# The opening of a hybrid-encoder step: x tiles requested at once, normalised on VectorE, high passes of two weight tiles first

## The diff under test

All 9 tiles of x are requested at the start from ScalarE's queue: eight into the four buffers of the later `w_ada` slices, one into `Q`. A later `w_ada` slice is loaded only after both x tiles in its buffer were transposed. ScalarE makes the inverse root alone, and VectorE scales the rows. TensorE transposes two tiles ahead of each of the first four `w_ada` slices, and the last tile ahead of the fifth. The high half of `h` is written by ScalarE from `M`, scale and shift in one instruction; VectorE writes the full value into `M` after that and the low halves follow. The sample tile is scaled first instead of before the third group. TensorE takes the high-`h` passes of both first weight tiles for all groups, then the low-`h` passes; the four `w_ada` slices that stood behind the first and the second tile follow together.

```diff
-            xt, xn = Q[:, 0:2, 0:D], Q[:, 2:4, 0:D]
+            xt = [wada[:, t // 2, t % 2 * D:(t % 2 + 1) * D] for t in range(NPT)] + [Q[:, 3, 0:D]]
...
@@ SyncE
+                                if i == 0 and m < SLICES:
+                                    hold(sp, "in_xT", 2 * m + 2)
                                 sp.dma_start(wada[:, m % SLICES, :], ...)
@@ ScalarE
-                    act.dma_start(xt[:, 0], xp_dram[0:P, :]).then_inc(sem("x_in0"), 16)
+                    for t in range(NT):
+                        act.dma_start(xt[t], xp_dram[t * P:(t + 1) * P, :] if t < NPT else xs_dram).then_inc(sem(f"x_in{t}"), 16)
...
-                        if following is not None:
-                            act.wait_ge(sem("in_xn"), t + 1)
-                            act.dma_start(xt[:, 1 - s], following).then_inc(sem(f"x_in{1 - s}"), 16)
...
-                        act.activation(xn[:, s], xt[:, s], ACT.Copy, scale=stat[:, s, 2:3]).then_inc(sem("in_xn"), 1)
+                    for t in range(NT):
+                        act.wait_ge(sem(f"x_in{t}"), 16)
+                        link(act.activation(junk[:, :], xt[t], ACT.Square, accum_out=stat[:, t, 0:1]))
+                        link(act.activation(stat[:, t, 1:2], stat[:, t, 0:1], ACT.Ln, scale=1.0 / D, bias=eps[:, :]))
+                        act.activation(stat[:, t, 2:3], stat[:, t, 1:2], ACT.Exp, scale=-0.5).then_inc(sem("in_rstd"), 1)
...
+                    act.wait_ge(sem("ada_gain"), 1)
                     for g in range(NG):
                         for k in range(KD):
-                            act.wait_ge(sem("h_full"), g * KD + k + 1)
-                            act.activation(h[:, 0, k, piece(g)], M[:, k, piece(g)], ACT.Copy).then_inc(sem("h_hi"), 1)
+                            tok = slice(g * G, min((g + 1) * G, NP_))
+                            act.activation(h[:, 0, k, tok], M[:, k, tok], ACT.Identity, scale=scale1[:, k, 0:1],
+                                           bias=shift1[:, k, 0:1]).then_inc(sem("h_hi"), 1)
+                        if g == 1:
+                            act.wait_ge(sem("h_sample"), 2)
+                            act.activation(h[:, 0, :, NP_:], M[:, :, NP_:], ACT.Copy).then_inc(sem("h_sample_hi"), 1)
@@ VectorE
+                    def normalise(t):
+                        dve.wait_ge(sem("in_rstd"), t + 1)
+                        dve.tensor_scalar(xt[t], xt[t], stat[:, t, 2:3], None, ALU.mult).then_inc(sem("in_xn"), 1)
+                    normalise(0)
+                    for t in range(NT):
+                        if t + 1 < NT:
+                            normalise(t + 1)
                         keep_tile(t)
...                                          # parameter columns after the ninth tile, not the fourth
                     for g in range(NG):      # the sample tile's two steps now stand ahead of this loop
                         for k in range(KD):
+                            dve.wait_ge(sem("h_hi"), g * KD + k + 1)
                             prompt = M[:, k, g * G:min((g + 1) * G, NP_)]
                             dve.tensor_scalar(prompt, prompt, scale1[:, k, 0:1], shift1[:, k, 0:1], ...)
                         for k in range(KD // 2, KD):
                             low_part(dve, g, k, "h_lo_dve")
@@ TensorE
                     for k in range(KD):
-                        if k == 3:
+                        if 2 * k < NPT:
+                            to_channels(2 * k)
+                            to_channels(2 * k + 1)
+                        elif 2 * k == NPT:
+                            to_channels(NPT)
+                        if k == 5:           # the parameter rows' transposes
...
+                    def first_products():
+                        def part(s, g, j): ...   # pass j of weight tile s for group g, 8 matmuls
+                        for g in range(NG):
+                            pe.wait_ge(sem("h_hi"), (g + 1) * KD)
+                            if g == NG - 1:
+                                pe.wait_ge(sem("h_sample_hi"), 1)
+                            for s in range(2):
+                                pe.wait_ge(sem("ws_lo"), s + 3)
+                                part(s, g, 0)
+                                part(s, g, 2)
+                        for s in range(2):
+                            for g in range(NG):
+                                pe.wait_ge(sem("h_lo_pool"), (g + 1) * KD // 2)
+                                pe.wait_ge(sem("h_lo_dve"), (g + 1) * KD // 2)
+                                part(s, g, 1).then_inc(sem("ws_mm"), 1)
```

More of the change, by code:

```diff
@@ L310, in build_trunk @@
             tiny = sb(ctx, "lb_steps", [P, 8, H])
-            xt, xn = Q[:, 0:2, 0:D], Q[:, 2:4, 0:D]
+            assert NPT == 2 * SLICES and ROUND == 2 * D
+            xt = [wada[:, t // 2, t % 2 * D:(t % 2 + 1) * D] for t in range(NPT)] + [Q[:, 3, 0:D]]
             junk = sb(ctx, "squares", [P, D])
-            stat = sb(ctx, "stat", [P, 2, 4])
+            stat = sb(ctx, "stat", [P, NT, 4])
             pada = pb(ctx, "p_ada", [P, 512])
@@ L333, in low_part @@
             def low_part(eng, g, k, name):
-                eng.wait_ge(sem("h_hi"), g * KD + k + 1)
+                eng.wait_ge(sem("h_full"), g * KD + k + 1)
+                if g == NG - 1:
+                    eng.wait_ge(sem("h_sample_hi"), 1)
                 eng.tensor_tensor(h[:, 1, k, piece(g)], M[:, k, piece(g)], f32(h[:, 0, k, piece(g)]), ALU.subtract) \
@@ L348, in _ @@
                     ws.start(sp)
-                    give_slots(sp, ["in_xT", "in_pT"])
-                    start_at_one(sp, ["in_xn", "qfi_pfree0", "qfi_pfree1"])
+                    give_slots(sp, ["in_pT"])
+                    start_at_one(sp, ["qfi_pfree0", "qfi_pfree1"])
                     sp.sem_inc(sem("ada_done"), SLICES)
@@ L429, in _ @@
                     act.wait_ge(sem("consts"), 2)
-                    def norm(u, s, following):
-                        t = u * 2 + s
-                        if following is not None:
-                            act.wait_ge(sem("in_xn"), t + 1)
-                            act.dma_start(xt[:, 1 - s], following).then_inc(sem(f"x_in{1 - s}"), 16)
[L437 to L442, removed]
-                        act.activation(xn[:, s], xt[:, s], ACT.Copy, scale=stat[:, s, 2:3]).then_inc(sem("in_xn"), 1)
[L445 to L450, removed]
+                    link = Link(act, sem("in_norm"))
+                    for t in range(NT):
[3 more added lines that the diff above has]
+                        act.activation(stat[:, t, 2:3], stat[:, t, 1:2], ACT.Exp, scale=-0.5).then_inc(sem("in_rstd"), 1)
                     act.wait_ge(sem("lb_shifted"), 1)
@@ L506, in keep_tile @@
                     def keep_tile(t):
-                        dve.wait_ge(sem("in_xT"), t + 3)
+                        dve.wait_ge(sem("in_xT"), t + 1)
                         dve.tensor_copy(M[:, :, t * P:(t + 1) * P], pT[:, t % 2].rearrange("p a (k t) -> p (a k) t", t=P)) \
@@ L513, in keep_rows @@
                         dve.tensor_copy(arow[:, :], pada[:, :]).then_inc(sem("ada_rows"), 1)
-                    for t in range(4):
+                    def normalise(t):
[5 more added lines that the diff above has]
+                            normalise(t + 1)
                         keep_tile(t)
@@ L520, in _ @@
                             .then_inc(sem("cols"), 1)
-                    for t in range(4, NT):
-                        keep_tile(t)
                     dve.wait_ge(sem("cols"), 6)
@@ L553, in _ @@
                     sample = M[:, :, NP_:].rearrange("p k (b l) -> p k b l", l=LS)
+                    for n, (op, par) in enumerate(((ALU.mult, scale1), (ALU.add, shift1))):
+                        dve.tensor_tensor(sample, sample, par[:, :, 1:C].unsqueeze(3).to_broadcast([P, KD, NB, LS]), op) \
+                            .then_inc(sem("h_sample"), 1)
+                        dve.wait_ge(sem("h_sample"), n + 1)
                     for g in range(NG):
[L555 to L559, removed]
                         for k in range(KD):
+                            dve.wait_ge(sem("h_hi"), g * KD + k + 1)
                             prompt = M[:, k, g * G:min((g + 1) * G, NP_)]
@@ L564, in _ @@
                         for k in range(KD // 2, KD):
-                            dve.wait_ge(sem("h_full"), g * KD + k + 1)
                             low_part(dve, g, k, "h_lo_dve")
@@ L619, in _, with to_channels @@
                     pe.wait_ge(sem("cs"), 1)
-                    for k in range(KD):
-                        if k == 3:
+                    def to_channels(t):
+                        pe.wait_ge(sem("in_xn"), t + 1)
+                        pe.wait_ge(sem("in_pT"), t + 1)
+                        for k in range(KD):
+                            last = pe.transpose(pT[:, t % 2, k // 4, (k % 4) * P:(k % 4 + 1) * P], xt[t][:, k * P:(k + 1) * P],
```

(24 more changed lines are left out.)

## The computation

```python
def rmsnorm(x, g):
    xf = x.astype(jnp.float32)
    y = xf * lax.rsqrt(jnp.mean(xf * xf, axis=-1, keepdims=True) + EPS)
    return (y * g.astype(jnp.float32)).astype(x.dtype)

cs = jax.nn.silu(c)
ada = cs @ w_ada[l] + b_ada[l]
sh1, sc1, gt1, sh2, sc2, gt2 = jnp.split(ada[:, None, :], 6, axis=-1)
h = rmsnorm(x, g_pre_mix[l]) * (1.0 + sc1) + sh1
q, f, i, g, bg, cg, xv = jnp.split(h @ w_in, [...], axis=-1)
...                                          # the mixer, the second sub-layer
```

## The kernel as it stood

| | before |
|---|---|
| median of 3 runs | 1960.13 us |
| lowest, highest | 1955.56, 1961.93 us |
| the profiled execution, its own time | 1959.94 us |
| its span | 1958.2 us |
| mean granted TensorE clock | 0.957 |
| TensorE matmul busy | 1803.3 us (92%) |
| VectorE, ScalarE, GpSimd busy | 874.4, 407.0, 625.8 us |
| HBM read, written | 116.99, 19.19 MB |

### Profiler output for the unedited kernel

How to read it: one execution, slowest core, us unless ns; L and a number is a source line. 1 busy time by engine, 2 the same in 40 slices (tenths; PEclk the granted TensorE clock), 3 DMA queues, 4 the chain that set the end, 5 groups by cost and what they waited for, 6 DMA issues and landing times. The chain is left out here.

```text
span 1958.2 us, 25863 instructions
## 1 busy us (share of the span) xinstructions
PE 1803.3 (92%) x9865; PEld 1681.1 (86%) x9865; DVE 874.4 (45%) x1145; ACT 407.0 (21%) x633; POOL 625.8 (32%) x306
## 2 busy tenths in 40 slices
PE   5599988888888899999999879999999999999996
PEld 2499988778778799999978879999999999999994
DVE  1610233576566500122243465455454554554556
ACT  4332311222222301200044211101101101101103
POOL 1323332111111133233245353333432432432424
PEclk7699998899999899999989989999999999999998
DMA  9145331211111011121042210201101101101204
GB/s 370 37 157 204 135 105 54 78 42 28 39 39 33 22 49 43 52 62 48 16 140 94 89 60 27 65 20 44 55 20 54 54 21 54 54 21 54 86 21 155
DMA packets 141393, 137.05 MB, mean 70 GB/s; under 512 B 4515, under 2 KB 126610, under 8 KB 138258
## 3 DMA queue, kind: packets, MB, share of 16 engines
q1 hardware_dynamic: 138306, 124.40, 19.7%
q10 hardware_dynamic: 3024, 11.80, 1.5%
HBM read 116.99 MB, written 19.19 MB: 70 GB/s over the span
## 5 line engine op out<-in xcount | busy, mean ns | idle before, releaser
L171 PE MATMUL p_up<-h,wup_halves 128*128 128x384 f32 x3024 | 528.7, 335 | 10.3 <-DVEq L1683 10.0
L171 PEld LDWEIGHTS p_up<-h,wup_halves 128*128 128x128 f32 x3024 | 526.7, 188 | 11.7 <-issue 10.3
L155 POOL TENSOR_TENSOR ws_halves<-ws_raw,ones 128x1024 fp32r<-128x1024 f32 (+1 forms) x60 | 101.1, 1686 | 670.9 <-PE p_ring L171 265.7
L1809 PE MATMUL p_down<-w_down_halves,mlp_hidden 128*128 128x512 f32 x1188 | 275.9, 393 | 6.3 <-DVE mlp_hidden L1687 3.4
L1809 PEld LDWEIGHTS p_down<-w_down_halves,mlp_hidden 128*128 128x128 f32 x1188 | 223.5, 189 | 56.2 <-DVE middle L1693 6.9
L171 PE MATMUL p_mix<-h,ws_halves 128*128 128x384 f32 x1152 | 207.1, 339 | 10.6 <-SPq L123 6.8
L171 PEld LDWEIGHTS p_mix<-h,ws_halves 128*128 128x128 f32 x1152 | 204.6, 192 | 11.7 <-issue 11.7
L171 PE MATMUL p_ring<-h,ws_halves 128*128 128x384 f32 x864 | 189.3, 366 | 8.0 <-SPq L123 5.2
L1693 DVE TENSOR_TENSOR middle<-middle,p_down 128x512 f32<-128x512 f32 x198 | 135.5, 687 | 121.4 <-PE p_down L1809 118.2
L171 PEld LDWEIGHTS p_proj<-h,ws_halves 128*128 128x128 f32 x864 | 154.2, 193 | 22.8 <-ACT h L461 14.4
L155 POOL TENSOR_TENSOR wup_halves<-wup_raw,ones 128x1024 fp32r<-128x1024 f32 x42 | 80.6, 1920 | 290.1 <-PE p_up L171 278.8
(11 more groups left out here) (221 smaller groups left out, 1901.8 us busy)
## 6 DMA issues: line engine op xcount, KB each, us to landing
wup_raw<-w_up SPq DMA_DIRECT2D x42, 512.0 KB, 3.8
w_ada_slice<-w_ada SPq DMA_DIRECT2D x16, 1024.0 KB, 6.5
ws_raw<-w_in SPq DMA_DIRECT2D x28, 512.0 KB, 5.6
w_down_raw<-w_down SPq DMA_DIRECT2D x11, 1024.0 KB, 5.9
w_ada_first<-w_ada SPq DMA_DIRECT2D x8, 1024.0 KB, 10.5
ws_raw<-w_bgate SPq DMA_DIRECT2D x16, 512.0 KB, 4.1
k_logf_v_scratch<-middle ACTq DMA_DIRECT2D x12, 576.0 KB, 2.8
x_after_mixer_scratch<-x_tile_mid SPq DMA_DIRECT2D x9, 512.0 KB, 2.6
```

The lines of the kernel that those rows point to most:

```text
L155: pool.tensor_tensor(hi, raw, ones[:, 0:1].unsqueeze(1).to_broadcast([P, k, P]), ALU.mult) \
L171: last = pe.matmul(out[:, 0:G], self.halves[:, s, a, kt * P:(kt + 1) * P], moving[:, b, kt, g * G:(g + 1) * G], start=(j == 0 and kt == 0) ...
L1809: last = pe.matmul(pdn[:, half, :], ff[:, a, f, t * P:(t + 1) * P], wd[:, b, f, half * HALF:(half + 1) * HALF], start=(j == 0 and f == 0), ...
```

## Timing with the edit

Faster: a run takes 1.4% less time than it did.

| | before | after |
|---|---|---|
| median | 1960.52 us (4 runs) | 1932.09 us (4 runs) |
| lowest, highest | 1955.56, 1961.93 us | 1928.61, 1934.59 us |
| ratio after / before, 95% interval | | 0.9862 (0.9839 to 0.9885) |
| span of the profiled execution | 1958.2 us | 1926.9 us |
| mean granted TensorE clock | 0.957 | 0.965 |

The kernel is 28.4 us faster by the medians (1960.52 - 1932.09), 1.4%. Nearly all of it is won by the start of the third weight tile: 111.30 - 82.78 = 28.5 us. Of that, 19.8 us lie ahead of the first step of h and 8.7 us behind it. The 8.7 us are 1.6 us of an earlier start of the matmuls, 4.2 us less waiting between them, and 2.8 us of matmul time, because fewer of the 144 matmuls run at the low clock (the 144 took 31.0 us before and take 28.3 now).

A forecast was written before the change was run, and what follows sets the result against it. The opening's waits for data and h were taken to bound TensorE's start of the third weight tile: 95 instead of 111.3 us, 16 us won, up to 30 with even sharing; it took 20, forecasting 1940 us, range 1926 to 1950.

The forecast's parts named there:

- When the last x tile lands: Opening, all nine x tiles queued beside w_ada: the last lands at 38 us instead of 53.
- an even share: Opening: x's 4.7 MB would need 24 us if ScalarE's queue shared the engines evenly with w_ada; alone 42.
- When scale and shift are ready: Opening, after x, transposes, four w_ada slices and VectorE's sums: near 57 us, some 7 us sooner.
- From there to the third tile: First two weight tiles: TensorE starts near 61, 96 high-half matmuls to about 82, 48 more near 91, w_ada slices to 95.
- The direct high halves: First group of h: high halves need 4 us, so TensorE starts the projection near 61 us instead of 70.7.
- What is won reaches the end: From the third weight tile on TensorE has work without gaps, so what is won by then should reach the end.
- The slower way: Opening: x and w_ada delay each other, x past 60 us, late slices, TensorE at low clock; near 1966 us, slower 0.02.

The follow-up runs named there:

- the opening: Kernel before plus all x tiles requested at once, VectorE scaling rows, new order of transposes and w_ada slices; h and passes as before: 1941.37 us, ratio 0.9912.
- h with the order of passes: Kernel before plus direct high halves of h, sample tile first, high-h passes of both tiles before low-h passes; x requests as before: 1948.52 us, ratio 0.9954.

## Looking back

### Why the prediction was right, with the opening mis-sized

The main cause of the 28.4 us is that TensorE begins the third weight tile 28.5 us sooner (82.8 instead of 111.3 us), and its larger part comes from requesting all x tiles at the start: with each tile requested only when the tile two before it had been scaled, as in the kernel before, and everything else changed, the third tile came 15.7 us later (98.45 against 82.78 us) and the kernel took 1945.4 us instead of 1932.1. The second part is the order of the passes: with each group's low-h pass between its high-h passes again, the third tile came 11.4 us later and the kernel took 1940.1 us.

**The forecast.** It said 1940 us and a range of 1926 to 1950, with 0.93 for faster. Measured were 1932.1 us. Direction and range held; the gain was 28 us instead of 20.

**When the last x tile lands: mis-sized, and the main error.** The forecast took 38 us, between 42 (the rate seen in the trace before) and 24 (an even share with `w_ada`). It was 22.9 us. It had one rate for the whole time, and the trace shows three. From 2 to 6 us SyncE's queue moved hardly anything, and x moved 1.31 MB almost alone. From 8 to 14 us x stood beside the large packets of `w_ada` (7.6 KB against 3.7) and moved 0.82 MB, 0.14 MB/us. From 14 to 20 us the packets of SyncE's queue held 0.6 KB on average, and x moved 2.00 MB against 0.32. In the last two stretches the queues moved nearly equal numbers of packets (221 and 219, 549 and 546), so that the bytes went by the size of a packet. The Trainium skill, page "DMA: Bandwidth & Descriptors", section "Queues, rings and completion order", has each DMA engine go round the queues that have work, a packet at a time. The equal counts agree with it, if the packets of the profile are the page's, which no run shows.

How many tiles are outstanding didn't change the rate beside `w_ada`: with the requests paced, x had the same 0.14 MB/us while both queues were at work (0.27 MB in 2 us). Requesting all at once lets x use the free time at the start and the time of the small packets, and leaves no stretch in which its queue moves nothing. At 0.14 MB/us throughout, the 4.7 MB of x would take some 34 us (an estimate from the rate of 8 to 14 us), and the forecast's 38 would have been near. That 22.9 us is close to the 24 of an even share is luck: the share was even in packets and not in bytes, and x had two better stretches besides.

**When scale and shift are ready: 13 us too late in the forecast.** It set 57 us, the landing of x plus transposes, four slices of `w_ada` and VectorE's sums. It was 44.3 us. With x in early, the last `w_ada` slices were the limit (the last began at 37.95 us, after a wait for its transfer). The engines had little time free ahead of that: 14.7 MB were moved in the first 40 us (14.6 before), and x and the first third of `w_ada` make 13.1 of them.

**From there to the third tile: right in sum.** The forecast had 38 us (57 to 95); it was 38.5 (44.3 to 82.8). The first matmul came 5.0 us after scale and shift (forecast 4), the 144 matmuls took 28.3 us (some 30), the wait inside them 1.8 (none), and the `w_ada` slices behind them 3.6 (4). The forecast counted on the high-h passes to fill the time in which the low halves are made, and so it was: the wait for low halves was 1.8 us, against 11.1 with the old order. VectorE needed 29.0 us for all low halves (44.3 to 73.3) where the forecast gave 25; 3.6 us of that are its two steps on the sample tile, which ran beside GpSimd's splits and took 6.1 us instead of 2.4.

**The direct high halves: not a cause of their own.** The forecast gave the first group 4 us and a start near 61 us. With the old order of passes, and high halves direct from scale and shift, the third tile came 0.7 us sooner than with h made the old way (94.22 against 94.96 us). Whether the new order would give as much with high halves copied from the full value, as before, was not run.

**Rows scaled on VectorE instead of ScalarE: some 4 us in the trace, nothing in the medians.** With ScalarE scaling them and everything else changed, the kernel took 1932.5 us (ratio to before 0.9858 against 0.9862), though in the trace the third tile was 4.2 us later and the phase `p_ring` 3.9 us. A gain of that size is less than these medians can tell.

**What is won reaches the end: right.** The start of the phase `p_ring`, 230 us behind the third tile, moved by 28.65 us (344.45 to 315.80) and the median by 28.4. The two halves of the change add up as well: alone, the opening gave 17.6 us (1941.4 against 1958.9 measured beside it) and h with the order of passes 10.7 us (1948.5 against 1959.2).

**The slower way: not met.** The forecast's strongest way to a slower kernel was that x and `w_ada` hold each other up, so that x lands past 60 us; for its 1966 us it gives no sum. They do share the engines, and in the first 40 us as much was moved as before. But x came in sooner (22.9 us), and the last `w_ada` slice was used at 37.95 us, where before it had been used at 48.72, behind the seventh x tile.

### What to carry to other kernels

When a phase needs several inputs before it can start, request them all at once, as far as there are buffers: here it brought the last of nine tiles in at 22.9 us, where the paced requests brought it at 50.8. Where a product is split into passes with different inputs, run the passes whose inputs are ready first, over several tiles if there are accumulators for them; it took a wait of 11.1 us to 1.8. A rate read from a trace is an average over stretches in which a queue was alone, beside large packets, beside small ones, or moved nothing; count its packets and those of the other queue in short windows before you scale it to another case.

### What the runs showed of the hardware

Two queues at work moved nearly equal numbers of packets, whatever their sizes: 221 and 219 with 3.7 and 7.6 KB on average, 549 and 546 with 3.6 and 0.6 KB. The queue with the larger packets then had the larger part of the bytes and of the engines' time.

A VectorE instruction of four elements, 0.17 us by itself, took 1.8 to 2.2 us when it ran beside GpSimd's split of a weight tile (128x1024, 1.9 to 2.4 us), and ended about when that ended. The instruction that finishes the scale went from 0.23 to 1.96 us, the two steps on the sample tile from 1.2 to 2.8 and 3.3 us. GpSimd was held in its turn, as four lines of the kernel after show:

```profile
44.13 1.90 POOL L155 TENSOR_TENSOR ws_halves<-ws_raw,ones 128x1024 fp32r<-128x1024 f32 x1
44.30 2.81 DVE L556 TENSOR_TENSOR middle<-middle,scale 128x1024 f32<-128x1024 f32 x1
46.11 3.21 POOL L158 TENSOR_TENSOR ws_halves<-ws_raw,ws_halves 128x1024 fp32r<-128x1024 f32 x1
47.15 3.25 DVE L556 TENSOR_TENSOR middle<-middle,shift 128x1024 f32<-128x1024 f32 x1
```

The first VectorE step ends at 47.11 us, 1.1 us after the split ahead of it has ended (46.03), and 1.2 us is what it took with GpSimd idle. The split at 46.11 us took 3.2 us instead of 2.35 and ended at 49.32, and the second VectorE step ended 1.1 us after that. Each looks held until the other's instruction has ended, and not slowed in proportion. It was seen for `TENSOR_SCALAR`, `TENSOR_TENSOR` and `SCALAR_TENSOR_TENSOR`; PSUM-reading instructions such as the copy of `p_ada` kept their 0.7 us. So a split that had been free, because VectorE waited for x at that time, costs VectorE its time once x is early. The Trainium skill, page "GPSIMD Engine Reference", section "1. Specifications", says that GpSimd shares its SBUF interfaces with VectorE, with contention for VectorE instructions with two SBUF inputs or in its two-port mode. The traces agree for `TENSOR_TENSOR` with two inputs in SBUF, and add the size; in which mode the `TENSOR_SCALAR` steps ran they don't show. What would be won by moving the splits was not tried.
